# Hybrid attention block on 8 cores: three pieces of the last own group moved behind the last half tile, branch A reordered, weight slots added three times

### What does this kernel compute?

```python
def reference(x, norm_gain, w_in, rel_bias_a, t5_bias, sinks_b, w_branch_a, w_branch_b, w_out, final_gain):
    h = rmsnorm(x, norm_gain)                        # x: (1, 1024, 2048)
    proj = h @ w_in                                  # 2048 columns in, 9472 out
    q_a, k_a, v_a, z_a, q_b, k_b, v_b, z_b, g_a, g_b = jnp.split(proj, ...)
    att_a = chunked_relbias_attention(q_a, k_a, v_a, rel_bias_a)   # 16 heads of 64, 9 chunks of 64 keys
    u_a = (jax.nn.silu(z_a) * att_a) @ w_branch_a
    att_b = sliding_window_sink_gqa(q_b, k_b, v_b, t5_bias, sinks_b)
    u_b = (jax.nn.silu(z_b) * att_b) @ w_branch_b
    mixed = jax.nn.sigmoid(g_a) * u_a + jax.nn.sigmoid(g_b) * u_b
    return rmsnorm(x + mixed @ w_out, final_gain)
```

### What does the change do?

The last own group (15) stood whole between the two halves of the last value tile, `("kv", 11, 0)` and `("kv", 11, 1)`. Now its pieces 0 to 4 stand there, and 5 to 7 follow the second half. The stages of pair 7 move with them: the value turn stands after own piece 5, and the values after the first piece of branch A (before: after its second and its fourth). In branch A, (0, 6) and (1, 6) are the fifth and sixth pieces instead of the sixth and seventh. Weight slots are added at three points: 2 once key/value tile 7 is done (in the space of `bias_b` and `kb`), 2 after branch B's last piece (`heads_b`), and 5 after own piece 3 of the last group (tokens): 18 slots at the end instead of 14. One final gain vector moves to other space. The other steps are the same in a different spelling.

```diff
-    *kv_steps(11, 0, ("own", 15)), *kv_steps(11, 1)]
+    *kv_steps(11, 0, ("own", 15, 0, 5)),
+    *kv_steps(11, 1, ("own", 15, 5, 8))]
...
-A_TICKS = [(2, 0), (2, 2), (2, 4), (3, 0), (3, 2), (0, 6), (1, 6), (3, 4), (2, 6), (3, 6)]
+A_TICKS = [(2, 0), (2, 2), (2, 4), (3, 0), (0, 6), (1, 6), (3, 2), (3, 4), (2, 6), (3, 6)]
...
-LATE_SLOTS = 5
-X_FREE = AT["own", len(GROUPS) - 1, MID - 1] + 1
-AT_LATE = -(-(X_FREE + SLOTS - 1) // SLOTS) * SLOTS
+X_FREE = max(AT["own", len(GROUPS) - 1, MID - 1], AT["kv", len(TILES) - 1, 0]) + 1
+B_FREE = AT["kv", 7, 1] + 1
+HEADS_FREE = AT["bb", OUT_BLOCKS - 1, BR_PIECES - 1] + 1
+ADDED = [("b", 2, B_FREE), ("heads", 2, HEADS_FREE), ("x", 5, X_FREE)]
+ADDED_AT = {name: SLOTS + sum(n for _, n, _ in ADDED[:i]) for i, (name, _, _) in enumerate(ADDED)}
+ALL_SLOTS = SLOTS + sum(n for _, n, _ in ADDED)
+
+def slot_table():
+    ring, place, last, table = list(range(SLOTS)), 0, {}, []
+    for g in range(PIECES):
+        for name, count, free in ADDED:
+            slots = list(range(ADDED_AT[name], ADDED_AT[name] + count))
+            if g == free + len(ring) and slots[0] not in ring:
+                ring[place:place] = slots
+        slot = ring[place]
+        table.append((slot, last.get(slot)))
+        last[slot] = g
+        place = (place + 1) % len(ring)
+    return table
...
     put(("own", 15), 3, ("a_exp", 7, 0))
-    put(("own", 15), 5, ("a_turn", 7, 0), ("a_scores", 7, 1), ("a_exp", 7, 1))
-    put(("own", 15), 7, ("kv_out", 11))
-    put(("kv", 11, 1), 3, ("own_out", 15), ("a_turn", 7, 1))
-    branch = {1: [("v_turn", 7)], 3: [("values", A, 7)], 4: [("gated_hi", A, 7), ("gated_lo", A, 7)],
-              5: [("u_out", 0)], 6: [("u_out", 1)], 7: [("mix_turn", 0)], 9: [("mix_turn", 1)]}
-    out = {4: [("u_out", 2)], 9: [("u_out", 3)], 12: [("mix_turn", 2)], 15: [("mix_turn", 3)]}
+    put(("own", 15), 4, ("a_turn", 7, 0), ("a_scores", 7, 1))
+    put(("kv", 11, 1), 0, ("a_exp", 7, 1))
+    put(("kv", 11, 1), 2, ("a_turn", 7, 1))
+    put(("kv", 11, 1), 3, ("kv_out", 11))
+    put(("own", 15), 5, ("v_turn", 7))
+    branch = {0: [("own_out", 15), ("values", A, 7)], 1: [("gated_hi", A, 7), ("gated_lo", A, 7)], 4: [("u_out", 0)],
+              5: [("u_out", 1)], 6: [("mix_turn", 0)], 8: [("mix_turn", 1)]}
+    out = {3: [("u_out", 2)], 8: [("u_out", 3)], 12: [("mix_turn", 2)], 15: [("mix_turn", 3)]}
```

More of the change, by code:

```diff
@@ L107 @@
 STEPS = [
[L108 to L120, removed]
-    *kv_steps(11, 0, ("own", 15)), *kv_steps(11, 1)]
+    *kv_steps(0, 0, ("own", 1, 0, 4)), *kv_steps(0, 1, ("own", 1, 4, 8)), *kv_steps(1, 0, ("own", 2)),
+    *kv_steps(1, 1, ("own", 3, 0, 4)), *kv_steps(2, 0, ("own", 3, 4, 8)), *kv_steps(2, 1, ("own", 4)),
+    *kv_steps(3, 0, ("own", 5, 0, 4)), *kv_steps(3, 1, ("own", 5, 4, 8)), *kv_steps(4, 0, ("own", 6)),
+    *kv_steps(4, 1, ("own", 7, 0, 4)), *kv_steps(5, 0, ("own", 7, 4, 8)), *kv_steps(5, 1, ("own", 8)),
+    *kv_steps(6, 0, ("own", 9, 0, 4)), *kv_steps(6, 1, ("own", 9, 4, 8)), *kv_steps(7, 0, ("own", 10)),
+    *kv_steps(7, 1, ("bb", 0, 0, 4), ("own", 11, 0, 4)), *kv_steps(8, 0, ("own", 11, 4, 8), ("bb", 1, 0, 4)),
+    *kv_steps(8, 1, ("own", 12)), *kv_steps(9, 0, ("bb", 2, 0, 4), ("own", 13, 0, 4)),
+    *kv_steps(9, 1, ("own", 13, 4, 8), ("ba", 0, 0, 3)), *kv_steps(10, 0, ("bb", 3, 0, 4), ("own", 14, 0, 4)),
+    *kv_steps(10, 1, ("own", 14, 4, 8), ("ba", 1, 0, 3)), *kv_steps(11, 0, ("own", 15, 0, 5)),
+    *kv_steps(11, 1, ("own", 15, 5, 8))]
 AT_STEPS = len(HEAD)
@@ L133, with loaded_behind @@
 PIECES = AT_OUT + OUT_TICKS
-LATE_SLOTS = 5
-X_FREE = AT["own", len(GROUPS) - 1, MID - 1] + 1
-AT_LATE = -(-(X_FREE + SLOTS - 1) // SLOTS) * SLOTS
+X_FREE = max(AT["own", len(GROUPS) - 1, MID - 1], AT["kv", len(TILES) - 1, 0]) + 1
[16 more added lines that the diff above has]
+    return table
+SLOT_TABLE = slot_table()
+def loaded_behind(g):
+    slot, before = SLOT_TABLE[g]
+    if before is None:
+        return max([0] + [free for name, count, free in ADDED if ADDED_AT[name] <= slot < ADDED_AT[name] + count])
+    return before + 1
 OUT_EARLY = OUT_TICKS // 2
@@ L458, in build @@
         heads_a = sb("heads_a", [P, 2, PAIRS, P], F32R)
+        heads_b_at = place[0]
         heads_b = sb("heads_b", [P, QUADS, 2, QUAD, P], F32R)
@@ L469, in build @@
         bias_a = sb("bias_a", [P, 2, CTX])
+        bias_b_at = place[0]
         bias_b = sb("bias_b", [P, 2, QUAD, WIN])
@@ L476, in build @@
         final_gain_sb = [z_t[:, mixer, :PAIRS // 2].rearrange("p u q -> p (u q)") for mixer in range(2)]
-        final_gain_sb += [tok[:, :], sb("last_gain", [P, HALF], where=[kb_at])[:, :]]
+        final_gain_sb += [tok[:, :], z_t[:, B, PAIRS // 2:].rearrange("p u q -> p (u q)")]
         assert place[0] <= nc.sbuf_usable_end, (place[0], nc.sbuf_usable_end)
         w_lo = sb("w_lo", [P, SLOTS, COLS], F32R, where=[w_at])
-        w_lo_late = sb("w_lo_late", [P, LATE_SLOTS, COLS], F32R, where=[x_at])
+        added_at = [bias_b_at, kb_at, heads_b_at, heads_b_at + 4 * COLS] + [x_at + 4 * COLS * n for n in range(5)]
+        added_raw = [sb(f"raw{SLOTS + n}", [P, COLS], where=[at]) for n, at in enumerate(added_at)]
+        added_lo = [sb(f"w_lo{SLOTS + n}", [P, COLS], F32R, where=[at]) for n, at in enumerate(added_at)]
+        assert len(added_at) == ALL_SLOTS - SLOTS and 4 * COLS * 5 <= 4 * KT // 2 * CTX
         part_b = sb("part_b", [P, HALF // 2], where=[p_at + 4 * 4 * HALF])
@@ L502, in build @@
         half_tokens = 4 * KT // 2 * CTX
-        here = [x_at]
-        raw_late = sb("raw_late", [P, LATE_SLOTS, COLS], where=here)
-        assert here[0] <= x_at + half_tokens
         here = [x_at + 2 * half_tokens]
@@ L555, in build @@
         x_start_ready = sem("x_start_ready")
-        raw_ready = [sem(f"raw_ready{s}") for s in range(SLOTS + LATE_SLOTS)]
+        raw_ready = [sem(f"raw_ready{s}") for s in range(ALL_SLOTS)]
         x_landed = [sem(f"x_landed{kt}") for kt in range(KT)]
@@ L624, in raw_use @@
         def raw_use(g):
[L626 to L631, removed]
+            slot = SLOT_TABLE[g][0]
+            return slot, len([n for n in range(g) if SLOT_TABLE[n][0] == slot])
         def raw_piece(g):
             slot = raw_use(g)[0]
-            return raw[:, slot] if slot < SLOTS else raw_late[:, slot - SLOTS]
+            return raw[:, slot] if slot < SLOTS else added_raw[slot - SLOTS][:, :]
         def lo_piece(g):
             slot = raw_use(g)[0]
-            return w_lo[:, slot] if slot < SLOTS else w_lo_late[:, slot - SLOTS]
+            return w_lo[:, slot] if slot < SLOTS else added_lo[slot - SLOTS][:, :]
         def wait_raw(eng, g):
@@ L732, in load_w @@
             def load_w(g):
[L733 to L738, removed]
+                if loaded_behind(g):
+                    sp.wait_ge(piece_used, loaded_behind(g))
+                if SLOT_TABLE[g] == (ADDED_AT["b"], None):
+                    sp.wait_ge(gated_ready, gated_use(B, QUADS - 1) + 1)
                 if g == 0:
@@ L755, in tick @@
                 nonlocal loaded
[L756 to L759, removed]
+                while loaded < PIECES and loaded_behind(loaded) <= g + 1:
+                    load_w(loaded)
+                    loaded += 1
             for g in range(SLOTS):
```

### What did one profiled run look like?

The page is one execution under the profiler, slowest core; times in us unless marked ns, Lnnn a source line. Parts: engine busy times, 40 slices in busy tenths (PEclk is TensorE's granted clock), DMA queues, the critical chain, the costliest instruction groups (busy, mean ns, idle before and its releaser), DMA issues.

```text
span 571.0 us, 8005 instructions; the slowest of 8 cores (561.8 to 571.0 us)
## 1 busy us (share of the span) xinstructions
PE 555.9 (97%) x3089; PEld 497.3 (87%) x3089; DVE 426.7 (75%) x510; ACT 358.5 (63%) x479; POOL 38.0 (7%) x25
## 2 busy tenths in 40 slices
PE   8999999999999999999999999999999999989993
PEld 8788889989997999999899998899889998878883
DVE  3998476776778977776977668667876588698892
ACT  5957436776559657566755756656755477566773
POOL 0754400000000000000000000000000000000021
PEclk9999999999999999999999999999999999998886
DMA  8997575788588676966965799788979888999942
GB/s 224 327 313 238 154 204 148 201 233 265 162 243 239 186 221 183 303 190 186 265 195 166 224 286 280 212 250 272 276 228 266 293 261 262 279 332 334 328 140 75
DMA packets 38790, 134.83 MB, mean 236 GB/s; under 512 B 4576, under 2 KB 5216, under 8 KB 38624
## 3 DMA queue, kind: packets, MB, share of 16 engines
q1 hardware_dynamic: 37024, 128.54, 75.4%
q10 hardware_dynamic: 1728, 5.78, 3.4%
HBM read 133.25 MB, written 1.05 MB: 235 GB/s over the span
## 4 chain that ended last, share of the span: by engine, by line
PE 91%; DVE 4%; ACT 2%; DMA 2%; issue 1%; SPq 0%; DVEq 0%; ACTq 0%
PE ps L887 30%; PE ps L810 18%; PE ps L811 18%; PE ps L812 18%; PE ps L978 2%; DVE w_lo L680 2%; PE ps L999 2%; DMA x_land<-x_t_in 2%; PE ps L1024 2%; DVE x_lo L1333 1%; PE ps L951 1%; PE ps L992 1%; ACT w_hi L675 1%; ACT probs L1232 0%; PE ps L964 0%
## 5 line engine op out<-in xcount | busy, mean ns | idle before, releaser
L680 DVE TENSOR_TENSOR w_lo<-raw,w_hi 128x1024 fp32r<-128x1024 f32 (+1 forms) x213 | 262.8, 1255 | 68.3 <-ACT w_hi L675 64.5
L675 ACT ACTIVATE w_hi<-raw 128x1024 fp32r<-128x1024 f32 (+1 forms) x213 | 222.2, 1055 | 108.7 <-PE ps L812 52.2
L810 PE MATMUL ps<-w_hi,x_hi 128*128 128x512 f32 (+1 forms) x341 | 134.1, 393 | 2.3 <-DVE w_lo L680 1.2
L811 PE MATMUL ps<-w_lo,x_hi 128*128 128x512 f32 (+1 forms) x341 | 132.1, 387 | 0.0
L812 PE MATMUL ps<-w_hi,x_lo 128*128 128x512 f32 (+1 forms) x341 | 132.0, 387 | 0.0
L887 PE MATMUL ps<-x_hi,w_hi 128*128 128x320 f32 x384 | 88.2, 311 | 0.0
L887 PE MATMUL ps<-x_hi,w_lo 128*128 128x320 f32 x384 | 87.5, 309 | 0.0
L887 PE MATMUL ps<-x_lo,w_hi 128*128 128x320 f32 x384 | 87.5, 309 | 0.0
L810 PEld LDWEIGHTS ps<-w_hi,x_hi 128*128 128x128 f32 x341 | 64.1, 188 | 15.4 <-DVE w_lo L680 2.5
L812 PEld LDWEIGHTS ps<-w_hi,x_lo 128*128 128x128 f32 x341 | 64.1, 188 | 13.4
L811 PEld LDWEIGHTS ps<-w_lo,x_hi 128*128 128x128 f32 x341 | 64.1, 188 | 11.2
(11 more groups left out here) (154 smaller groups left out, 629.5 us busy)
## 6 DMA issues: line engine op xcount, KB each, us to landing
raw<-weights_in SPq DMA_DIRECT2D x212, 512.0 KB, 6.9
raw_late<-weights_in SPq DMA_DIRECT2D x15, 512.0 KB, 11.1
x_land<-x_t_in SPq DMA_DIRECT2D x15, 320.0 KB, 14.2
bias_a<-place_a_in ACTq DMA_DIRECT2D x7, 640.0 KB, 7.7
residual<-x_own_in SPq DMA_DIRECT2D x1, 1024.0 KB, 11.7
bias_a<-place_a_in SPq DMA_DIRECT2D x1, 640.0 KB, 8.5
bias_b<-place_b_in SPq DMA_DIRECT2D x1, 512.0 KB, 9.5
bias_b<-place_b_in ACTq DMA_DIRECT2D x1, 512.0 KB, 8.1
```

The costliest lines, as they stand in the source:

```text
L675: nc.scalar.activation(w_hi[:, g % SPLIT, part], raw_piece(g)[:, part], ACT.Copy).then_inc(hi_ready, 1)
L680: nc.vector.tensor_tensor(lo_piece(g)[:, part], raw_piece(g)[:, part], w_hi[:, g % SPLIT, part].bitcast(F32), ALU.subtract).then_inc(lo_re ...
L810: nc.tensor.matmul(out_ap, s_hi, m_hi, start=first, stop=False, skip_group_check=shared)
L811: nc.tensor.matmul(out_ap, s_hi, m_lo, start=False, stop=False, skip_group_check=shared)
```

### How fast was the old version?

| | before |
|---|---|
| median of 3 runs, us | 569.1 |
| profiled execution: its own time, us | 572.8 |
| profiled execution: span of the slowest core (1), us | 571.0 |
| spans of cores 0 to 7, us | 570.8, 571.0, 566.3, 561.8, 567.6, 563.6, 562.7, 565.5 |
| mean granted TensorE clock of cores 0 to 7 | 0.976, 0.976, 0.993, 0.997, 0.991, 0.996, 0.996, 0.993 |
| PE busy, us (share of span) | 555.9 (97%) |
| DVE busy, us (share) | 426.7 (75%) |
| ACT busy, us (share) | 358.5 (63%) |
| chain of work that ended last: PE, DVE, ACT, DMA | 91%, 4%, 2%, 2% |
| weights: median us from issue to landing | 6.9 (9 slots), 11.1 (the 5 late slots) |

### Did it help?

The edit hardly moved the run time (-0.24%).

The kernel after takes 567.36 us (median of 7 runs, 566.61 to 568.23); before, the median is 569.1 us (568.75 to 569.81 in six runs beside it; a seventh took 619.54 us and is not in the ratio). The ratio of the two, run beside each other, is 0.9976 with a 95% interval of 0.9965 to 0.9986: about 1.4 us less by the ratio, 1.7 us by the medians.

A forecast was written before the change was run, and what follows sets the result against it. TensorE, busy 97% of the span, was taken as the bound. 2.36 - 0.7 - 0.3 = 1.4 us less gave 567.7 us, drawn down to 567.4 us for the clock; range 563.8 to 570.3 us.

The forecast's parts named there:

- faster as the likeliest case: Whole kernel: faster by over 0.2% given 0.60, within 0.2% 0.22, slower by over 0.2% 0.18.
- The 2.36 us come off: Branch A, TensorE's wait for pair 7's gated values: 2.8 us more work ahead covers it, all 2.36 us gone.
- 0.7 us for the turn of pair 7's first head, now too early: After own piece 4: the turn comes before its probabilities are ready, a new wait of about 0.7 us.
- 0.3 us for VectorE's backlog at the first mix turn: Behind the last half tile: VectorE loses its catch-up pause, so an estimated 0.3 us of waiting at the first mix turn.
- Nothing for the added slots: Output projection, transfers at their limit: three more fast pieces there, four more slots store ahead; nothing counted.
- 0.3 us for the clock: Cores 1 and 3 at granted 0.81 and 1.00: a possible clock gain draws the time from 567.7 to 567.4 us.
- The way to the other side: Branch and projection: VectorE's backlog and short weight supply cause 3 to 4 us of waits, about 570.6 us; slower 0.18.

### Why was the prediction right in its time and wrong in two of its terms?

The kernel went from 569.1 to 567.36 us; 567.4 us was forecast, with faster as the likeliest case. The time and the direction were right, but one term was mis-sized and another under-weighed, and by luck they cancelled.

**The main cause of the measured gain is the clock, and the idle time that let it fall.** Before, TensorE stood idle for 2.36 us in branch A on every core. Around the end of that idle time some cores fell to half clock (0.427 us for a 512-column matmul instead of 0.228), which cost each 1.3 to 1.6 us, and the metric is the slowest of eight. With the idle time 6 of 14 traced cores fell, without it none of 22. The kernel before with that idle time merely filled by nine useless matmuls kept its schedule (469.6 us from the first key/value step to the last output product) and had a mean core span of 563.94 us (8 spans) instead of 565.18 us on the same chip. The change does the same by useful work. With the wait put back into the new order, three of four cores fell again. The Trainium skill, page "TensorE: Matmul & The Clock Gate", section "Part 1: The HAM clock gate", says that idling throttles the array to 1.2 GHz and activity releases it, and gives 426.7 ns from start to start for 512 columns at that level; the traces agree, with 0.427 us behind the idle time and 0.228 us again with TensorE kept busy.

**The 2.36 us come off: right.** The forecast was that three pieces between pair 7's values and the first piece that needs them cover the wait. It is gone on all eight cores.

**0.7 us for the turn of pair 7's first head, now too early: right.** It waits 0.62 us for its probabilities.

**0.3 us for VectorE's backlog at the first mix turn: the step that failed.** The forecast priced the loss of VectorE's pause at 0.3 us of waiting at the first of the two mix turns (the transposes of the gated sum ahead of the output projection). It measured 0.37 us there and 0.91 us more from the first to the second, 1.3 us in all. The cause was named, but the second turn was left out; ahead of it VectorE, busy 9.93 of 10 us, has the second branch sum, two weight splits and the first turn's own split, and it began that last one 2.1 us after its inputs were ready. Moving both turns one piece later moved the wait to the weight splits and gained 0.25 us. Leaving out most of two additions of 0.69 us on VectorE gained 1.1 us. So the removed idle time had been VectorE's time to catch up: before, it waited 0.59 us for TensorE ahead of the first branch sum, and after it came to that sum behind three weight splits without a gap. More than half of the 2.36 us (1.3 us) came back so. The schedule gained 0.35 us where 1.4 us was forecast.

**Nothing for the added slots: right on the mean.** The new order with 14 slots instead of 18 had a mean core span of 563.57 us against 563.68 us (on another chip), and the old order with 18 slots 564.80 us against 564.86 us with 14. But one of two traced cores of the new order with 14 slots lost 1.8 us waiting for weights at the end, so they may be a margin; that they prevent this is not shown.

**0.3 us for the clock: too little, and for the wrong drop.** The forecast looked at the two cores that ran at 0.81 to the end, in an execution that took 572.8 us and not the 569.1 us of the median. That level also came on cores running the new order without the wait, so it needs no wait. The short fall to half clock on core 4, in the same trace, was the one that hung on the wait. Without such falls the mean core span comes down by about 0.9 us: 564.86 - 563.57 = 1.29 us between the old order and the new one, both with 14 slots and on the same chip, less the 0.35 us of the schedule.

**The way to the other side** (3 to 4 us of new waits) took place in part: 1.9 us of new waits, 0.62 + 0.37 + 0.91, not enough to eat up 2.36 us.

What stays open: how the 1.3 us of the mean core turn into the 1.4 us of the slowest one was not followed run by run, since it also depends on the kernel's first 90 us, where cores differ by 4 to 5 us. An estimate from the profiled executions fits: a kernel's time was 1.8 to 1.9 us above its slowest span (572.8 and 571.0 us before, 567.36 and 565.5 us after), so the late-starting core that fell before (567.6 us) stands for 569.4 us, near the median of 569.1 us, and the latest-starting one that did not fall (566.3 us) for 568.1 us.

### What carries over to other kernels?

Where traces show it, price a wait on TensorE in two parts: its length, and the fall of the clock behind it on some of the cores. With eight cores and the slowest one as the metric, the second part can be the larger, and useful or even useless matmuls in the gap remove it. When a wait is removed, ask what the engine that ended it did with the pause: here VectorE was catching up, and the time came back at the next places where TensorE needs it. Compare cores over a stretch that begins behind the uneven start; 0.35 us shows there at once, and is lost among the spans, which differ by some 4 us from core to core.

### What did the runs show of the hardware?

- An idle time of 2.36 us on TensorE was enough to lower its clock, but not always: 6 of 14 cores that had it fell to half clock, between 0.3 us before its end and 1.3 us behind it, and were back at full clock about 3 us later, for a loss of 1.3 to 1.6 us. In the same stage none of 22 cores fell whose idle times in branch A were at most 0.74 us.
- A granted clock of 0.81, between the two levels, held on cores 0 and 1 of the kernel before from 506 us on, while cores 2 and 3 of the same die ran at 1.00 at the same time. The Trainium skill, page "TensorE: Matmul & The Clock Gate", section "Seeing it yourself", tells of a current limit at 13/16 of the clock that takes the whole die; the level agrees with the trace, the extent does not: it took two cores of the die's four.
